# Hybrid decoder block on 8 cores: 16-wide blocks turned by VectorE instead of through memory

## The chip, the cores and the metric

One Trainium2 chip, all 8 of its cores, one program on each. The cores do not talk to each other. The metric is the time of one execution in device microseconds, which is that of the slowest core: 281.95 us as the median of 3 runs (281.35 to 283.2).

## What is computed

One layer of a decoder with 256 tokens of width 1024, everything in float32. Its input is normalised and projected; two token mixers work side by side (a gated delta rule, "GDN", and a sparse attention, "NSA"); their outputs are gated, mixed and added to the input; a feed-forward layer with 16,384 experts follows (PEER: each of 8 heads picks 16 experts per token, and gathers their rows).

The part that matters here is the triangular system of the delta rule:

```python
a_mat = jnp.where(strict, jnp.einsum('bhnid,bhnjd->bhnij', k_beta, k) * decay, 0.0)
tri = a_mat + jnp.eye(c, dtype=a_mat.dtype)
u = lax.linalg.triangular_solve(tri, v * beta[..., None], left_side=True, lower=True, unit_diagonal=True)
```

and, behind the mixers, the merge and the choice of experts:

```python
x = x + (sigmoid(gA) * yA + sigmoid(gB) * yB) @ W_o
x = x + PEER(rms_norm(x, norm_ffn))      # top-k over product keys, gather u and v of each expert
```

## The kernel before

**Split.** Each core owns 32 tokens (QN). It computes keys and values of all tokens up to its own, as a window of 256, and queries, gates and experts for its 32 alone. The program is the same on every core.

**Weights.** 78 tiles of 512 KB are streamed into a ring of 18 slots by SyncE, in the order of use; six tiles (LATE) go to free places of the arena instead. A refill waits until TensorE has used the slot's last tile (`tiles_used`, which counts them in order). The constants T_K, T_NK, T_MERGE and so on are a tile's place in the stream. SyncE works its queue strictly in order, so whatever it waits for holds every later refill. Between refills it also carries the bias table to memory and back (L358 to L364), half of the scatter of the blocks (L329, L368), their load (L371), and the eight transfers of the return (L334, L377).

**Order.** There is no planner: each engine's instructions are written out in one order, tied by semaphores, and each engine waits in line. PSUM is eight banks, assigned by hand, so an evacuation also frees a bank for a later product.

**The inverse.** For each of the 8 heads and both halves of 128 tokens, `AT` holds the strictly upper triangular matrix (transposed). The inverse is built in `TT` by doubling: first the sixteen-wide diagonal blocks, then 32, 64 and 128. For the first step VectorE solves all blocks at once (L1292 to L1310) with one block on each of the 128 partitions: 8 positions along the diagonal x 2 halves x 8 heads. In `AT` a block lies across 16 partitions, so it must be brought onto one partition. `blocks_out` (L329) writes the diagonal blocks of `AT` to memory, four of the eight from SyncE and four from ScalarE; SyncE loads them as `Ub` (128 x 256, L371). The solution `Tb` is written to memory by ScalarE (L982) and SyncE puts it into `TT` with eight transfers (`blocks_in`, L334). TensorE then turns the blocks (transposes of `TT`, L647), and goes on with products against `AbT` (a masked copy of `AT`, VectorE's L1287) and `TT`, up to 128. Between the dependent steps of this stand projections of the values (`v_tile`).

**Around it on TensorE.** Keys, the four NSA projections (T_NK), queries, compression of keys and values (`compress`, which reads `kcbd`, made by VectorE's `compressed`, L1281), the output gate Z, and the merge gates in four blocks of four tiles (`rows` with T_MERGE and T_MERGE2, each followed by `to_columns`). Two of the four stand ahead of the inverse, two inside it, behind the last value tile. Behind the inverse come the delta rule, the branch outputs, W_o, the expert queries and keys. VectorE picks the experts; POOL starts a gather for each of 32 (head group, rank) slots (L1642), 128 rows of 8 KB each, and VectorE, ScalarE and TensorE work on them as they land.

In VectorE's queue the solution stands ahead of the query convolution (L1319 to L1325), of the bias, and of the scores' evacuation (L1337).

## Time and profile before

| what | value |
|---|---|
| median of 3 runs | 281.95 us |
| profiled execution, its own time | 284.38 us |
| its span on the slowest core (5) | 282.6 us |
| spans of the 8 cores | 271.8 to 282.6 us |
| PE / DVE / ACT / POOL busy | 195.2 / 145.3 / 70.9 / 54.2 us |
| DMA | 78.88 MB, mean 279 GB/s |

The page's chain of waits gives PE 42%, DMA 27%, DVE 15% and issue 10% of the span. The span is what the core took from its first to its last instruction; the execution's time is about 1.8 us longer. PE is TensorE, DVE is VectorE, ACT is ScalarE, SP is SyncE. In the timelines "idle" is the time for which the engine stood still just ahead of the piece, and the arrow names what released it. The granted clock is a share of 2.4 GHz: 1.00 is 2.4, 0.50 is 1.2.

### The profile page before, as it was taken

Reading aid. Unit: us, or ns where it says so; the run is one execution under the profiler, and the core shown is the slowest. Engines: PE = TensorE matmul, PEld = TensorE weight load, DVE = VectorE, ACT = ScalarE, POOL = GpSimd, SP = SyncE. Lnnn points to the kernel's source line nnn. Section 1 sums busy time; section 2 is a strip of 40 time slices with the busy share of each in tenths; the row PEclk is TensorE's granted clock in tenths of the full one; section 3 lists DMA queues with packets and bytes.
Section 4 is the critical chain, followed back from the end, with each engine's and each line's share of the span. In section 5 each row is a group of like instructions: output and inputs, shape, how many; then the busy total and the mean of one; then the engine's idle time right before and its main releaser. Section 6 shows DMA issues by size and latency. Waiting matters only on the chain.

```text
span 282.6 us, 5589 instructions; the slowest of 8 cores (271.8 to 282.6 us)
## 1 busy us (share of the span) xinstructions
PE 195.2 (69%) x2303; PEld 141.7 (50%) x2303; DVE 145.3 (51%) x409; ACT 70.9 (25%) x185; POOL 54.2 (19%) x56
## 2 busy tenths in 40 slices
PE   8799998995859999989998888134302644333333
PEld 8678977873647999869996677000000100000000
DVE  2416555949903326353033327764798864454462
ACT  4412284212442354432031101150202110000003
POOL 3700000000001200000000012727400884454000
PEclk9999999999795799996569979755555555555555
DMA  6999985859979997984575971999999999999990
GB/s 186 299 308 333 331 305 191 243 176 366 314 179 369 341 299 235 313 232 148 174 274 180 294 293 19 331 292 324 341 341 351 333 351 337 350 346 346 343 360 19
DMA packets 22538, 78.88 MB, mean 279 GB/s; under 512 B 6557, under 2 KB 7589, under 8 KB 18544
## 3 DMA queue, kind: packets, MB, share of 16 engines
q1 hardware_dynamic: 15840, 43.96, 47.6%
q0 software_dynamic: 4912, 33.87, 34.9%
q10 hardware_dynamic: 1760, 0.69, 1.1%
q8 instruction: 18, 0.29, 0.5%
q14 instruction: 8, 0.07, 0.1%
HBM read 78.11 MB, written 0.40 MB: 278 GB/s over the span
## 4 chain that ended last, share of the span: by engine, by line
PE 42%; DMA 27%; DVE 15%; issue 10%; ACT 2%; POOL 2%; ACTq 0%; SPq 0%; DVEq 0%; POOLq 0%
PE ps L391 37%; DMA arena<-in_experts,arena 20%; DMA arena<-in_x 2%; DMA arena<-in_tokw 2%; DMA u_scratch<-arena 2%; POOL arena L1642 1%; DVE arena L1301 1%; PE ps L647 1%; PE ps L414 1%; DMA arena<-u_scratch 1%; PE ps L732 1%; DVE arena L1266 1%; DVE arena L1200 1%; DVE arena L1501 1%; DVE arena L1499 1%
## 5 line engine op out<-in xcount | busy, mean ns | idle before, releaser
L391 PE MATMUL ps<-arena 128*32 128x256 f32 (+9 forms) x628 | 76.5, 427 | 50.1 <-DVE arena L1567 42.0
L391 PEld LDWEIGHTS ps<-arena 128*32 128x32 f32 (+4 forms) x628 | 45.7, 167 | 77.5 <-DVE arena L1567 66.2
L391 PE MATMUL ps<-ring,arena 128*32 128x128 f32 (+3 forms) x960 | 41.1, 313 | 29.6 <-DVE arena L1567 16.7
L391 PEld LDWEIGHTS ps<-ring,arena 128*32 128x32 f32 (+1 forms) x960 | 29.9, 126 | 38.6 <-DVE arena L1567 20.2
L1582 DVE CUSTOM_DVE_ANT_0 arena<-arena 128x1024 f32<-128x1024 f32 x28 | 34.3, 1223 | 21.3 <-DMA arena<-in_experts,arena 21.3
L391 PE MATMUL ps<-arena,ring 128*128 128x256 f32 x192 | 43.7, 382 | 0.2 <-ACT arena L926 0.2
L1642 POOL DMA_INDIRECT arena<-in_experts,arena x28 | 36.2, 1292 | 36.0 <-PE ps L391 20.4
L391 PEld LDWEIGHTS ps<-arena,ring 128*128 128x128 f32 x192 | 35.9, 191 | 5.5 <-issue 0.5
L1134 ACT ACTIVATE arena<-arena 128x1 f32<-128x1 f32 x32 | 6.5, 203 | 69.6 <-DVE arena L1582 69.6
L1200 DVE SCALAR_TENSOR_TENSOR arena<-arena,small 128x256 f32<-128x256 f32 x24 | 11.6, 484 | 13.5 <-ACT arena L926 12.9
L894 ACT ACTIVATE arena<-ps 128x128 f32<-128x128 f32 (+1 forms) x17 | 4.8, 282 | 43.9 <-PE ps L391 43.9
L1567 DVE SCALAR_TENSOR_TENSOR arena<-cst,arena 128x32 f32<-128x32 f32 x32 | 8.1, 252 | 8.6 <-ACT arena L1134 8.6
L1623 POOL MEMSET xt<- 128x512 f32 x1 | 0.5, 525 | 57.3 <-PE ps L391 57.3
L1630 POOL COPY arena<-arena 128x1024 f32<-128x1024 f32 x1 | 1.2, 1165 | 51.5 <-DVE arena L1475 51.5
L1208 DVE SCALAR_TENSOR_TENSOR arena<-arena 128x256 f32<-128x256 f32 (+1 forms) x10 | 4.0, 398 | 7.4 <-ACT arena L1032 5.5
L1355 DVE COPY arena<-ps 128x128 f32<-128x128 f32 x5 | 1.4, 289 | 12.3 <-PE ps L414 12.3
L1642 POOL DMA_INDIRECT ring<-in_experts,arena x3 | 3.8, 1268 | 15.6 <-PE ps L391 15.1
L925 ACT ACTIVATE arena<-ps 128x256 f32<-128x256 f32 x8 | 3.1, 384 | 14.7 <-PE ps L391 14.7
L414 PE MATMUL ps<-cst,arena 128*128 128x128 f32 x18 | 6.0, 343 | 0.0
L1582 DVE CUSTOM_DVE_ANT_0 arena<-ring,arena 128x1024 f32<-128x1024 f32 x4 | 4.9, 1223 | 1.8 <-DMA ring<-in_experts,arena 1.7
L1176 DVE TENSOR_TENSOR arena<-ps,par 128x512 f32<-128x512 f32 x4 | 2.8, 689 | 4.8 <-PE ps L441 4.8
L414 PEld LDWEIGHTS ps<-cst,arena 128*128 128x128 f32 x18 | 2.5, 146 | 4.4 <-issue 3.3
(260 smaller groups left out, 223.6 us busy)
## 6 DMA issues: line engine op xcount, KB each, us to landing
ring<-in_stream SPq DMA_DIRECT2D x72, 512.0 KB, 9.6
arena<-in_stream SPq DMA_DIRECT2D x6, 512.0 KB, 8.5
arena<-in_tokw SPq DMA_DIRECT2D x2, 592.0 KB, 5.1
arena<-in_x SPq DMA_DIRECT2D x2, 512.0 KB, 5.0
arena<-in_experts,arena POOLq DMA_INDIRECT x28, 19.2
cst<-in_consts ACTq DMA_DIRECT2D x1, 281.0 KB, 9.5
arena<-bias_scratch SPq DMA_DIRECT2D x4, 64.0 KB, 2.1
msk<-in_masks POOLq DMA_DIRECT2D x1, 144.0 KB, 6.8
```

Of the source, the lines that this page charges most:

```text
L391: return pe.matmul(o, lhsT, rhs, start=start, stop=stop, skip_group_check=True)
L414: m = pe.transpose(bank(b, j * P, P), rowbuf[:, group % 2, j * P:(j + 1) * P], ident)
L647: m = pe.transpose(bank(g, q * P, P), TT[:, i, h0 + q, :], ident)
L732: m = pe.transpose(bank(2 * i, q * P, P), convv[:, q, i * P:(i + 1) * P], ident)
L894: act.activation(rowbuf[:, group % 2, 0:n], bank(b, 0, n), ACT.Copy, scale=scale)\
L925: act.activation(dst[:, n, TAPS - 1:], bank(b, 0, T), ACT.Copy)
L1134: act.activation(gelu[:, n:n + 1], dots[:, n:n + 1], ACT.Gelu_apprx_tanh).then_inc(sem("gelu_done"), 1)
L1200: m = stt(out=dst[:, n, :], in0=src[:, n, j:j + T], scalar=taps[:, w0 + TAPS * n + j:w0 + TAPS * n + j + 1], in1=dst[:, n, :], op0=ALU.mul ...
L1208: return stt(out=out, in0=half_tanh, scalar=1.0, in1=half, op0=ALU.add, op1=ALU.mult)
L1567: stt(out=La[:, n % 2, :], in0=own_of, scalar=gelu[:, n:n + 1], in1=gate_f[:, n:n + 1].broadcast_to([P, QN]), op0=ALU.mult, op1=ALU.mult)\
L1582: dve.tensor_tensor_reduce(prod, gslot[n % GSLOTS][:, 0:D], hrow, 1.0, 0.0, ALU.mult, ALU.add, dots[:, n:n + 1]).then_inc(sem("dots_done"), 1)
L1642: pool.indirect_dma_start(gslot[n % GSLOTS], None, experts, bass.IndirectOffsetOnAxis(ap=eidx[:, n:n + 1], axis=0))\
```

## The change

The blocks are no longer taken through memory. Four VectorE transposes of 32 partitions (a band holds two blocks) write `turned`, 128 x 512; two masked operations pick from it, for each partition, the one block of its pair, as `Ub`. After the same solution one transpose of 128 x 512 turns `Tb` back, written twice, and POOL multiplies it by the mask into `TT`, one operation for each band. `turned` lies where `convk` was and `Sb` will be, so the scores' evacuation now waits for POOL.

With it, much is moved. POOL takes `compressed` (both) and `AbT` from VectorE, and the four reads of the bias table from SyncE; ScalarE takes the table's write. SyncE only refills the ring. Two blocks of merge gates (8 tiles) come forward, ahead of the last two NSA projections; the other two stand where the first two stood; ScalarE copies out the gates of the first two. The value tiles go behind the merge gates; the first is projected ahead of the turn, the others in halves between the dependent steps of the inverse. The value transposes go behind the last product of the inverse. The LATE tiles are other ones.

```diff
-T_NK = T_K + N_K
-T_Q = T_NK + N_NK
+T_NK = (4, 5, 14, 15)
+T_MERGE = (6, 10, 32, 36)
+T_Q = T_NK[-1] + 1
...
-T_MERGE = T_Z + N_Z
-T_V = T_MERGE + N_MERGE // 2
-T_MERGE2 = T_V + N_V
-T_B = T_MERGE2 + N_MERGE // 2
+T_V = T_MERGE[3] + N_MERGE // 4
+T_B = T_V + N_V
...
+        BAND = 2 * BLK
+        turned = at(10404, 2 * BLK * BLK)
+
+        def block_columns(full, band):
+
+            rows = slice(BAND * band, BAND * band + BAND)
+            return full.rearrange("p i h (b s c) -> p b c s (i h)", b=4, s=2)[rows, band]
+
...
             for n in range(N_TILES):
...
-                if n == NSLOT + T_NK:
-
-                    sp.wait_ge(sem("am_evac"), 4)
-                    for b in range(NBLK // 2):
-                        blocks_out(sp, b)
-                    sp.wait_ge(sem("U_out"), 16 * NBLK)
-                    sp.dma_start(Ub, u_scratch).then_inc(sem("U_in"), 16)
-                if n == NSLOT + T_CMP + 1:
-
-                    sp.wait_ge(sem("Tb_out"), 16)
-                    sp.wait_ge(sem("zeroed"), 2)
-                    for b in range(NBLK):
-                        blocks_in(sp, b)
...
-            project_part(6, T_NK + 1, 4, KT).then_inc(sem("tiles_used"), 1)
-            project(4, T_NK + 2)
-            project(2, T_NK + 3)
+            project_part(6, T_NK[1], 4, KT).then_inc(sem("tiles_used"), 1)
+            rows(7, T_MERGE[0], own_h)
+            rows(4, T_MERGE[1], own_h)
+            to_columns(7, G_MERGE[0])
+            pe.wait_ge(sem("am_evac"), 2)
+            project(0, T_NK[2])
+            to_columns(4, G_MERGE[1])
+            project(2, T_NK[3])
+            pe.wait_ge(sem("merge_folded"), 1)
...
+            v_tile(0)
+
+
+            pe.wait_ge(sem("T16_in"), 4)
             for g in range(4):
...
-            v_tile(0)
+            pe.wait_ge(sem("pc_in"), 2)
+            probs_turned(0)
+            v_tile(1, 0, 4)
...
-            rows(6, T_MERGE2, own_h)
+            v_tile(2, 4)
...
-            pe.wait_ge(sem("gates_fold"), 4)
-            rows(6, T_MERGE2 + 4, own_h)
...
@@ VectorE
-            compressed(0)
-            for g in range(4):
-                i, h = g // 2, slice(HP * (g % 2), HP * (g % 2) + HP)
-                tt(AbT[:, i, h], AT[:, i, h], over(level, HP), ALU.mult).then_inc(sem("AbT_ready"), 1)
-
-
-            dve.wait_ge(sem("U_in"), 16)
+            for band in range(4):
+                m = dve.transpose(turned[BAND * band:BAND * band + BAND, :], block_columns(AT, band))
+            link(m)
+            halves = turned.rearrange("p (c b r) -> p b r c", c=BLK, b=2)
+            link(ts(Ub3, halves[:, 0], group_of[:, 0:1], None, ALU.mult))
             dve.wait_ge(sem("zeroed"), 5)
+            link(stt(out=Ub3, in0=halves[:, 1], scalar=group_of[:, 1:2], in1=Ub3, op0=ALU.mult, op1=ALU.add))
...
+            dve.transpose(turned, Tb3.rearrange("p r c -> p c r").unsqueeze(2).broadcast_to([P, BLK, 2, BLK]))\
+               .then_inc(sem("solved"), 1)
...
-            compressed(1)
             dve.wait_ge(sem("BT_in"), 1)
+            dve.wait_ge(sem("T16_in"), 4)
...
@@ POOL
+            compressed(0)
+            for g in range(4):
+                i, h = g // 2, slice(HP * (g % 2), HP * (g % 2) + HP)
+                pool.wait_ge(sem("am_evac"), 2 * i + 2)
+                pool.tensor_tensor(AbT[:, i, h], AT[:, i, h], over(level, HP), ALU.mult).then_inc(sem("AbT_ready"), 1)
+            pool.wait_ge(sem("AbT_ready"), 4)
+            compressed(1)
+
+            pool.wait_ge(sem("solved"), 1)
+            for band in range(4):
+                rows = slice(BAND * band, BAND * band + BAND)
+                pool.tensor_tensor(TT.rearrange("p i h (b s c) -> p b (i h) s c", b=4, s=2)[rows, band],
+                                   turned[rows, :].rearrange("p (c s n) -> p n s c", c=BLK, s=2),
+                                   group_of[rows, :].unsqueeze(1).unsqueeze(3).broadcast_to([BAND, 2 * H, 2, BLK]),
+                                   ALU.mult).then_inc(sem("T16_in"), 1)
+                pool.wait_ge(sem("T16_in"), band + 1)
```

## Rows read from the trace of the kernel before

**Rows 1.** List of cores: span and mean granted TensorE clock.

```profile
core 2: 273.2 us, clock 0.787
...
core 5: 282.6 us, clock 0.759
```

**Rows 2.** Chain of waits, core 5: start us, length us, what.

```profile
53.31 5.12 DMA u_scratch<-arena
58.45 2.29 DMA arena<-u_scratch
...
253.57 19.88 DMA arena<-in_experts,arena
```

**Rows 3.** Core 5 by stretches: length, busy of each engine, clock, DMA share, GB/s.

```profile
13.00:39.00 26.00, 25.96 (x139) 22.15 (x140) 12.13 (x44) 8.48 (x28) 0.58 (x2) 1.00 1.00 332
70.00:76.00 6.00, 5.57 (x127) 4.19 (x127) 5.87 (x15) 2.93 (x5) 0.00 (x0) 0.72 0.98 311
76.00:91.00 15.00, 10.76 (x185) 8.78 (x184) 3.54 (x15) 5.00 (x20) 0.19 (x1) 0.79 0.89 275
129.00:146.00 17.00, 17.00 (x149) 15.49 (x150) 4.14 (x7) 3.60 (x6) 0.00 (x0) 0.50 0.56 188
182.00:282.00 100.00, 35.51 (x272) 6.80 (x272) 59.05 (x156) 16.02 (x48) 36.25 (x27) 0.50 0.92 318
```

**Rows 4.** Timeline, POOL, core 5: start, length, line, operation [idle before].

```profile
91.30 1.04 POOL L1624 TENSOR_TENSOR arena<-arena,small 128x512 f32<-128x512 f32 x1
...
173.01 1.07 POOL L1642 DMA_INDIRECT arena<-in_experts,arena  x1 [9.54 <-DVE arena L1513]
```

**Rows 5.** Timeline, PE, core 5, 50 to 92 us.

```profile
50.17 8.90 PE L391 MATMUL ps<-arena,ring 128*128 128x256 f32 x40
59.00 5.56 PE L391 MATMUL ps<-ring,arena 128*64 128x256 f32 x96
...
66.75 0.33 PE L414 MATMUL ps<-cst,arena 128*128 128x128 f32 x1
70.43 1.50 PE L391 MATMUL ps<-arena 64*128 64x256 f32 x8 [3.35 <-DVE arena L1330]
...
84.62 1.87 PE L391 MATMUL ps<-ring,arena 128*32 128x128 f32 x27 [3.18 <-issue]
...
91.36 3.65 PE L647 MATMUL ps<-cst,arena 128*128 128x128 f32 x16 [0.68 <-DVE arena L1373]
```

**Rows 6.** Timeline, PE, core 5, 92 to 138 us.

```profile
94.80 3.70 PE L391 MATMUL ps<-arena,ring 128*128 128x256 f32 x16
...
120.93 1.95 PE L391 MATMUL ps<-ring,arena 128*32 128x128 f32 x64
...
134.22 3.64 PE L391 MATMUL ps<-ring,arena 128*32 128x128 f32 x64
```

**Rows 7.** Timeline, DVE, core 5.

```profile
49.39 2.48 DVE L1266 TENSOR_TENSOR arena<-ps,arena 128x512 f32<-128x512 f32 x4 [0.65 <-PE ps L391]
...
60.76 0.18 DVE L1292 TENSOR_SCALAR arena<-arena 128x8 f32<-128x8 f32 x1 [3.77 <-DMA arena<-u_scratch]
...
67.79 0.30 DVE L1319 COPY arena<-ps 128x140 f32<-128x140 f32 x1
...
91.51 0.85 DVE L1385 TENSOR_TENSOR small<-small 128x6 f32<-128x6 f32 x1
```

**Rows 8.** Groups by form, DVE, core 5: count, busy us, mean ns, idle before.

```profile
L1200 DVE SCALAR_TENSOR_TENSOR arena<-arena,small 128x256 f32<-128x256 f32 x24 | 11.6, 484 | 13.5 <-ACT arena L926 12.9
...
L1287 DVE TENSOR_TENSOR arena<-arena,cst 128x512 f32<-128x512 f32 x4 | 2.5, 686 | 0.0
...
L1301 DVE TENSOR_TENSOR arena<-arena 128x512 f32<-128x512 f32 x2 | 2.2, 1079 | 0.1
```

**Rows 9.** Stretch of core 2, columns as in rows 3.

```profile
129.00:146.00 17.00, 15.82 (x276) 13.71 (x277) 7.25 (x18) 4.70 (x10) 0.00 (x0) 1.00 0.74 257
```

**Rows 10.** Timeline, PE, core 1: the turn of the blocks.

```profile
93.29 1.94 PE L647 MATMUL ps<-cst,arena 128*128 128x128 f32 x16 [0.68 <-DVE arena L1373]
```

More of the change, by code:

```diff
@@ L54 @@
 N_TILES = T_WQ + N_WQ + N_SK
-LATE = {T_OUT + j: NSLOT + j for j in range(4)}
+LATE = {T_WQ + j: NSLOT + j for j in range(4)}
 LATE.update({T_WQ + 6: NSLOT + 4, T_WQ + 7: NSLOT + 5})
@@ L711, in _ @@
                 m.then_inc(sem("T_done"), 1)
+            v_tile(3, 0, 4)
+            for i in range(TT_):
+                pe.wait_ge(sem("T_ready"), 7 + i)
+                for h in range(H):
+                    m = mm(ps[second, 1 + 2 * i, 64 * h:64 * h + 64], AT[first, i, h, second], Tm64[first, i, h, :],
+                           start=(h == 0))
+                m.then_inc(sem("Y_done"), 1)
+            v_tile(3, 4)
             pe.wait_ge(sem("pcT_evac"), 1)
@@ L739, in _ @@
                 m.then_inc(sem("YTT_done"), 1)
-            pe.wait_ge(sem("gates_fold"), 4)
-            rows(6, T_MERGE2 + 4, own_h)
+            pe.wait_ge(sem("silu_done"), N_K + 1 + N_V)
+            for i in range(TT_):
+                for q in range(HP):
+                    m = pe.transpose(bank(2 * i, q * P, P), convv[:, q, i * P:(i + 1) * P], ident)
+                m.then_inc(sem("tr_done"), 1)
             pe.wait_ge(sem("TT_ready"), 7)
@@ L1418, in _ @@
                 m.then_inc(sem("TT_ready"), 1)
-            values_conv(3)
-            values_silu(3)
-            fold(3, 6, mg[:, 8:12, :])
+            for n in (2, 3):
+                values_conv(n)
+                values_silu(n)
+            for i in range(TT_):
+                dve.wait_ge(sem("YTT_done"), 7 + i)
+                ts(TT[0:64, i, :, 64:P], ps[0:64, 4 + i, :].rearrange("p (h t) -> p h t", h=H), -1.0, None, ALU.mult)\
+                    .then_inc(sem("TT_ready"), 1)
             for i in range(TT_):
@@ L1718, in _layout @@
     pairs = np.concatenate(pairs)
-    by_columns(w_in, nk, T_NK)
+    for n in range(N_NK):
+        by_columns(w_in, nk[P * n:P * n + P], T_NK[n])
     stream[T_NQ:T_NQ + N_NQ] = by_rows(w_in[:, q0 + pairs])
@@ L1722, in _layout @@
     merge = by_rows(w_in[:, m0:m0 + 2048])
-    stream[T_MERGE:T_V], stream[T_MERGE2:T_B] = merge[:8], merge[8:]
+    for n in range(4):
+        stream[T_MERGE[n]:T_MERGE[n] + 4] = merge[4 * n:4 * n + 4]
     v_cols = [ar(kv0 + ((b * 2 + 1) * G) * DH, kv0 + ((b * 2 + 1) * G) * DH + P) for b in (1, 2)]
@@ L1775 @@
     scratch = nc.dram_tensor("bias_scratch", (H, N_BIAS), F32, kind="Internal").ap()
-    u, t = [nc.dram_tensor(n, (P, BLK * BLK), F32, kind="Internal").ap() for n in ("u_scratch", "t_scratch")]
-    build(nc, bias_scratch=scratch, u_scratch=u, t_scratch=t, out=out, **aps)
+    build(nc, bias_scratch=scratch, out=out, **aps)
     maps = [{"in_" + k: v for k, v in {**shared, **mine}.items()} for mine in own]
```

203 lines of the change are left out of this document (91 added, 112 removed).

## The prediction

> **What bounds the kernel now.** I read the list of cores first: the time is that of core 5, span 282.6 us; core 2 does the same work in 273.2 [rows 1]. Next the end of the chain of waits [rows 2]: it is gathers of expert rows, some 20 us each from issue to landing, and the stretches show the DMA queues 92% busy at 318 GB/s from 182 us on, while PE is idle for two thirds [rows 3]. That stage starts with the first gather on POOL at 173.01 us [rows 4] and takes 282.6 - 173.0 = 109.6 us. Nothing of the change touches it, so I take it as a constant, and the question is how much sooner the first gather comes.
>
> Ahead of it PE bounds: in its timeline from 50 us on [rows 5, 6] nearly all pieces touch. What is lost there is this. First, 3.35 us of idling before the scores at 70.43, ended by VectorE's L1330 [rows 5]. VectorE is late because the blocks go through memory: its product `AT` is complete at 49.39 + 2.48 = 51.87, the scatter takes 5.12 us, the load 2.29, and the solution starts at 60.76, after 3.77 us of waiting for that load, and runs to 67.79 [rows 2, 7]. Second, waits called "issue", for which the profile shows no cause, as the 3.18 us ahead of 84.62 [rows 5]. Third, TensorE's clock: on average it stands at 0.72 and 0.79 in 70 to 91 us, which is about 9.7 us at 1.2 GHz, behind the idle times that end at 70 and 84 us; and at 0.50 from 129 to 146 us, where PE was busy throughout and where core 2 keeps 1.00 [rows 3, 9]. No wait of PE in these rows is for a tile of the weight stream, so a SyncE that only refills is worth nothing by itself.
>
> **What the change removes, adds and moves.** I sum on core 5, from 50.17 us, where the projections after the block products begin.
>
> *Up to the turning of the blocks (line 647).* PE keeps the projections (8.90), the query products (5.56) and the small work behind them, to 66.75 + 0.33 = 67.1, so 2.6 [rows 5]. From 70 to 91 us it is busy 5.57 + 10.76 = 16.33 us [rows 3]; with 3.4 and 6.3 us of it at half clock (the missing 0.28 and 0.21, doubled), that is 16.33 - 4.85 = 11.5 us at 2.4 GHz. Added are two gate blocks at 1.95 each, as the one at 120.93 [rows 6], and their two turn-overs, 0.33 each as at 66.75 [rows 5]. Sum: 8.9 + 5.56 + 2.6 + 11.5 + 3.9 + 0.66 = 33.1. I keep the other idling of this stretch, 20.9 - 16.3 = 4.6 us (mostly issue waits), because nothing in the change addresses it; I drop the 3.35, and with it the first fall of the clock, which it preceded; the second I drop too, as a choice (it is in rival b). That gives 50.17 + 37.7 = 87.9. The first value tile now stands ahead of the turn, 3.70 [rows 6]: the turn starts at 91.6, against 91.36 [rows 5]. This stretch shows no gain of its own, but carries 8.3 us more work.
>
> *From there to the first gather.* Before: 173.01 - 91.36 = 81.65. Gone are the value tile (3.70), two gate blocks, 1.95 and 3.64 (the latter at half clock) [rows 6], their turn-overs, 0.66, and the turn itself runs at full clock, 1.94 as on core 1 [rows 10] instead of 3.65: 11.66 in all. The value tiles are cut in halves and put between dependent steps, but PE did not idle there before, so I give nothing for that. 70.0 are left, and the first gather comes at 161.6, 11.4 us sooner. A core without the late fall gains some 1.7 us less (1.95 for 3.64), but starts ahead of core 5.
>
> *VectorE.* Four transposes of 32 x 512 elements, two operations of 128 x 256, the old solution, one transpose of 128 x 512. No row has a VectorE transpose. Below it stands the plain product of 128 x 512, 0.69, above it the one with spread operands, 1.08 [rows 8]. I take 0.69, since a transpose reads each element once as the plain product does. Then 51.87 + 4 x 0.69 + 2 x 0.48 (L1200's 128 x 256 [rows 8]) + 7.03 + 0.69 = 63.3 us; by the upper end 65.3. PE ends the small work behind the query products at 50.17 + 8.9 + 4.6 + 5.56 + 2.6 = 71.8, so PE no longer waits for the solution; this cover is 6 to 8 us. The Trainium skill ("VectorE: DVE Perf Modes", section "The three transpose paths") has a 128 x 128 bf16 transpose at 311 ns; an estimate by four times that is 1.24 us for 512 columns, which would put the solution at 66.1, inside the same cover.
>
> *POOL.* It takes the compression sums (4 of 64 x 240, twice), `AbT` (4 of 128 x 512) and the four spreads into `TT`. Its one row of that kind is 1.04 for 128 x 512 [rows 4], where VectorE's L1287 has 0.69 [rows 8]. The sums scale to about 0.55 each. POOL works on them between 45 and 58 us, when nobody needs them: the compression product is due near 70, `AbT` near 96. The spreads cost 4 x 1.04 = 4.2 after the solution; at the upper end each is dearer by VectorE's ratio of spread to plain, 1.08 / 0.69 x 1.04 = 1.63, in all 6.5. So `TT` is filled between 67.5 and, behind a late solution at 67.8, 74.3. VectorE's score step, which now waits for it, is due at 73; behind it on VectorE stand the maxima and the query rows, which ACT and PE want. Up to 1.3 us is at stake.
>
> What POOL does to VectorE: a VectorE product of six elements at 91.51 took 0.85 us, and ended at 92.36 with POOL's two-operand product of 91.30 + 1.04 = 92.34 [rows 4, 7]. So POOL's work until 58 can hold the first steps of the solution by up to 2.5 us (to 65.8, with dear transposes 67.8). A rule says the same against this change: in the Trainium skill ("SBUF — State Buffer", section "SBUF: two separate sides") a VectorE operation with two SBUF inputs and a GpSimd one exclude each other for a whole instruction; by it the solution ends near 66, without it at 63.3. By that rule, the trace agrees at 91.51.
>
> *Queues.* SyncE refills as tiles are used. A tile of 0.524 MB takes 1.58 us at 332 GB/s [rows 3]. If tile 22 lands by 53, tile 39, the last gate tile ahead of the values, lands at 53 + 17 x 1.58 = 80; PE wants it near 86. The bias table's write moves to ACT and its four reads to POOL, ahead of 45 us where POOL is idle; the bias is due at 70. ACT loses four scatters and the return's write, and gains two evacuations.
>
> The sum: 282.6 - 11.4 = 271.2 of span, 284.38 - 11.4 = 273.0 for the profiled execution. That execution lies 2.4 us above the median of the runs shown, 281.95, so the forecast is 281.95 - 11.4, **270.5 us**.
>
> **Rivals.** (a) *The late fall goes too.* With fewer idle times ahead, core 5 may keep 1.00 from 129 to 146 us as core 2 does [rows 3, 9]. Of these 17 us, 3.64 are counted; half of the rest is 6.7 more. Then the cores that gain less set the end, and I give 265. Against it: PE was busy through all of the fall, so idle time alone did not make it.
> (b) *Issue waits grow.* The gate blocks are many short instructions in a row, and the 3.18 stands in such a block [rows 5]. Moved ahead and packed, they could wait as long twice more, with POOL's 1.3 us, and bring the second fall of the clock back: 277.5.
> (c) *Nothing is gained.* The exposed part of the trip was only 3.35 us, the return was covered (the turn at 91.36 was released by L1373 [rows 5]), and new waits of PE for its own evacuations in the changed order eat the rest: 281.5.
> (d) *Slower: the granted clock in the inverse.* From the turn on, the small products sit closer to each other than before. A fall of 17 us, as in 129 to 146 [rows 3], costs 8.5; two more of them between 92 and 125 us cost 17: 270.5 + 17 = 287.5. It decides from 14.2 us lost, 28 us at half clock. Against it: from 95 to 120 us the same products ran here at full pace, 1.95 for the block at 120.93 [rows 6], and the means over the whole span are 0.759 and 0.787 [rows 1].
>
> **How the numbers follow.** Forecast 0.55, (a) 0.18, (b) 0.13, (c) 0.07, (d) 0.07. The range leaves out (c) and (d), and the best of (a): from 263 (a, 2 us better) to 278.5 (b, and 1 us of VectorE's upper bounds). Within 1%, 279.1 to 284.8, about what a measurement can't tell from no change: 0.07, from (c). Slower by more: 0.06, from (d). Faster by more: 0.87.
>
> **What would show it.** In the profile after, the solution starts near 56 us with no wait for a DMA and ends between 63 and 66; the score products no longer wait for VectorE; the turn starts near 91.6 behind the first value tile; POOL's first gather is at 161 to 162, and the stage behind it still takes 109 us. The prediction is wrong if POOL's spreads take over 3 us each, if PE waits for stream tiles between 75 and 90 us, or if the clock falls where it did not.

## The result, and the profile after

Over 11 runs each, in turns on the same chip, the changed kernel takes 285.0 us in the median (283.71 to 290.8), the kernel before 281.95; the ratio is 1.0086, 95% interval 1.0055 to 1.0117. The change makes the kernel slower by 0.9%; 270.5 us had been forecast, and the range ended at 278.5. (Ratios and intervals leave out executions in a slower state, told by a lower clock or longer spans on one die of the chip; medians do not, and the profiles of a_few4 and a_shift below are of such executions.) Its profiled execution took 284.12 us, against 284.38 before; the two agree by chance, so I read stages and not totals.

First the list of cores, and from the page the line of DMA packets and the queue of the stream.

```profile
core 3: 282.3 us, clock 0.776
...
core 5: 271.8 us, clock 0.788
```

```profile
DMA packets 17706, 78.36 MB, mean 278 GB/s; under 512 B 2173, under 2 KB 2693, under 8 KB 13712
...
q8 instruction: 18, 0.29, 0.4%
...
PE 47%; DMA 26%; DVE 12%; issue 10%; ACT 2%; POOL 2%; SPq 0%; DVEq 0%; POOLq 0%
...
ring<-in_stream SPq DMA_DIRECT2D x72, 512.0 KB, 14.9
```

The slowest core is now 3. The small packets of the trip through memory are gone (17,706 packets, 22,538 before). But a tile of the stream now takes 14.9 us from issue to landing; the page of before has 9.6 in this place. SyncE, which waits for nothing but free slots now, keeps a longer queue ahead of the DMA engines.

What the title says works. The timeline of VectorE on core 3 after the change:

```profile
58.49 4.41 DVE L1267 STREAM_TRANSPOSE arena<-arena 32x512 f32<-32x512 f32 x4
62.94 0.77 DVE L1270 TENSOR_SCALAR arena<-arena,cst 128x256 f32<-128x256 f32 x1
63.74 0.93 DVE L1272 SCALAR_TENSOR_TENSOR arena<-arena,cst 128x256 f32<-128x256 f32 x1
64.71 0.53 DVE L1273 TENSOR_SCALAR arena<-arena 128x8 f32<-128x8 f32 x1
...
72.04 1.04 DVE L1296 STREAM_TRANSPOSE arena<-arena 128x512 f32<-128x512 f32 x1
...
75.93 0.30 DVE L1303 COPY arena<-ps 128x140 f32<-128x140 f32 x1 [2.53 <-PE ps L387]
```

`AT` is complete at 57.17 + 1.29 = 58.5 (its last row is shown further down), the solution starts at 64.71, 6.2 us later, and no wait for a DMA stands in between (before: 3.77 us of it, and 8.9 us from `AT` to the solution [rows 7]). VectorE then waits 2.53 us for TensorE: the solution is off the path that sets the end. The timeline of TensorE on the same core:

```profile
76.61 1.09 PE L364 MATMUL ps<-ring,arena 128*32 128x64 f32 x62
80.68 0.27 PE L364 MATMUL ps<-ring,arena 128*32 128x64 f32 x2 [2.97 <-issue]
...
81.78 2.08 PE L364 MATMUL ps<-arena 64*128 64x256 f32 x8 [0.43 <-issue]
...
84.88 4.59 PE L364 MATMUL ps<-ring,arena 128*32 128x64 f32 x128
...
95.57 1.07 PE L364 MATMUL ps<-ring,arena 128*32 128x128 f32 x30 [2.29 <-issue]
...
99.88 6.14 PE L364 MATMUL ps<-arena,ring 128*128 128x256 f32 x16
105.85 1.91 PE L634 MATMUL ps<-cst,arena 128*128 128x128 f32 x16
```

Ahead of the score products (now at 81.78) the 3.35 us behind VectorE of [rows 5] are gone, and 2.97 + 0.43 us of "issue" stand there instead. A second such wait, 2.29 us, ends at 95.57 and a fall of the clock follows: the first value tile takes 6.14 us against 3.70 [rows 6]. The turn starts at 105.85. In stretches of core 3 (columns as in [rows 3]):

```profile
82.00:95.00 13.00, 11.13 (x251) 8.66 (x251) 5.33 (x13) 6.29 (x18) 0.00 (x0) 0.78 0.98 336
95.00:105.00 10.00, 9.43 (x73) 7.85 (x74) 5.33 (x20) 1.46 (x6) 2.57 (x3) 0.66 1.02 333
...
129.00:146.00 17.00, 16.11 (x191) 14.22 (x192) 7.49 (x16) 5.66 (x12) 0.00 (x0) 1.00 0.38 139
182.00:282.00 100.00, 35.53 (x272) 6.84 (x272) 58.69 (x153) 14.85 (x46) 35.17 (x26) 0.50 0.92 314
```

The clock is 0.78 and 0.66 from 82 to 105 us, and 1.00 from 129 to 146 us, where core 5 had 0.50 before [rows 3]. The stage of the gathers looks as before. The timeline of POOL on core 3:

```profile
49.48 3.05 POOL L1612 TENSOR_TENSOR arena<-arena,par 64x240 f32<-64x240 f32 x4 [11.37 <-ACT arena L948]
56.89 4.99 POOL L1622 TENSOR_TENSOR arena<-arena,cst 128x512 f32<-128x512 f32 x4 [4.37 <-DVE arena L1263]
61.96 3.24 POOL L1612 TENSOR_TENSOR arena<-arena,par 64x240 f32<-64x240 f32 x4
73.23 5.86 POOL L1629 TENSOR_TENSOR arena<-arena,cst 32x512 f32<-32x512 f32 x4 [8.03 <-DVE arena L1296]
...
171.36 1.09 POOL L1655 DMA_INDIRECT arena<-in_experts,arena  x1 [10.22 <-DVE arena L1490]
```

The first gather comes at 171.36 here; the slowest core of before had 173.01 [rows 4].

For the comparison of kernels I take means over the eight cores of one profile each, between the first product with a stream tile (20 to 25 us) and the first gather. "Issue" and "for VectorE" are TensorE's idle times by what the timeline names ahead of its pieces; "low clock" is the sum over the stretches of (1 - granted clock) x length; "the rest" is what is left when all idle time and the low clock are taken off.

| us, mean of 8 cores | before (two profiles) | after (two profiles) |
|---|---|---|
| idle, issue | 6.7, 7.1 | 10.8, 12.4 |
| idle for VectorE | 8.2, 6.8 | 4.6, 4.9 |
| low clock | 10.1, 7.6 | 7.0, 8.2 |
| the rest of this span | 121.1, 121.8 | 122.9, 122.9 |
| `AT` complete to turn | 38.2, 37.0 | 45.1, 44.8 |
| turn to first gather | 76.5, 75.0 | 67.7, 70.8 |
| first gather at | 168.1, 165.4 | 167.5, 170.4 |
| first gather to end | 109.2, 109.05 | 110.35, 110.05 |

What TensorE no longer waits for VectorE (some 3 us) it waits for "issue" (4 to 5 us more).

### The profile page after: what moved, and what is told of

It reads as the page before. It is cut to its first block, busy times and chain, and to the rows that moved or that the text cites. A ratio compares the mean times of both kernels' runs of the same rounds, so it can differ in the third digit from the quotient of the medians.

```text
span 282.3 us, 5585 instructions; the slowest of 8 cores (271.8 to 282.3 us)
## 1 busy us (share of the span) xinstructions
PE 191.3 (68%) x2303; PEld 136.1 (48%) x2303; DVE 147.3 (52%) x402; ACT 70.5 (25%) x187; POOL 72.8 (26%) x76
## 2 busy tenths in 40 slices
DMA packets 17706, 78.36 MB, mean 278 GB/s; under 512 B 2173, under 2 KB 2693, under 8 KB 13712
## 4 chain that ended last, share of the span: by engine, by line
PE 47%; DMA 26%; DVE 12%; issue 10%; ACT 2%; POOL 2%; SPq 0%; DVEq 0%; POOLq 0%
PE ps L364 43%; DMA arena<-in_experts,arena 21%; DMA arena<-in_tokw 3%; DMA arena<-in_x 2%; POOL arena L1655 1%; PE ps L387 1%; PE ps L634 1%; DVE arena L1194 1%; DVE arena L1478 1%; DVE arena L1476 1%; DVE arena L1479 1%; DVE small L1248 0%; ACT L943 0%; DVE arena L1466 0%; DVE arena L1508 0%
## 5 line engine op out<-in xcount | busy, mean ns | idle before, releaser
L364 PE MATMUL ps<-arena 128*32 128x256 f32 (+9 forms) x628 | 73.6, 422 | 52.2 <-DVE arena L1544 43.9
L364 PEld LDWEIGHTS ps<-arena 128*32 128x32 f32 (+4 forms) x628 | 42.0, 159 | 81.7 <-DVE arena L1544 68.1
L364 PE MATMUL ps<-ring,arena 128*32 128x128 f32 (+3 forms) x960 | 38.0, 298 | 29.4 <-DVE arena L1544 16.1
L364 PE MATMUL ps<-arena,ring 128*128 128x256 f32 x192 | 47.2, 399 | 0.2 <-ACT arena L912 0.2
L364 PEld LDWEIGHTS ps<-ring,arena 128*32 128x32 f32 (+1 forms) x960 | 27.7, 120 | 38.1 <-DVE arena L1544 19.6
L364 PEld LDWEIGHTS ps<-arena,ring 128*128 128x128 f32 x192 | 37.0, 199 | 6.4 <-issue 0.7
L1612 POOL TENSOR_TENSOR arena<-arena,par 64x240 f32<-64x240 f32 x8 | 5.8, 727 | 11.9 <-ACT arena L948 11.4
L1629 POOL TENSOR_TENSOR arena<-arena,cst 32x512 f32<-32x512 f32 x4 | 5.6, 1407 | 8.3 <-DVE arena L1296 8.0
L1597 POOL DMA_DIRECT2D arena<-bias_scratch x4 | 2.2, 563 | 17.1 <-DMA bias_scratch<-arena 17.1
L1622 POOL TENSOR_TENSOR arena<-arena,cst 128x512 f32<-128x512 f32 x4 | 5.0, 1276 | 4.4 <-DVE arena L1263 4.4
## 6 DMA issues: line engine op xcount, KB each, us to landing
ring<-in_stream SPq DMA_DIRECT2D x72, 512.0 KB, 14.9
```

What stands on the lines that cost most here:

```text
L364: return pe.matmul(o, lhsT, rhs, start=start, stop=stop, skip_group_check=True)
L1612: pool.tensor_tensor(kcbd[rows, s, 16 * a:16 * a + 16, g, 0:NCMP], src[:, :, a:a + NCMP], each(pe_cols, NCMP), ALU.add).then_inc(sem("kcbd ...
L1622: pool.tensor_tensor(AbT[:, i, h], AT[:, i, h], over(level, HP), ALU.mult).then_inc(sem("AbT_ready"), 1)
L1629: pool.tensor_tensor(TT.rearrange("p i h (b s c) -> p b (i h) s c", b=4, s=2)[rows, band], turned[rows, :].rearrange("p (c s n) -> p n s c ...
```

## The experiments

**What "issue" is.** TensorE's 2,303 matmuls and 2,303 weight loads are 4,606 instructions, and its queue q8 moved 18 packets, 0.29 MB, above: one packet of 16 KB for every 256 instructions. Counted by the matmuls that stand ahead of them, nearly all issue waits over 0.5 us are at 596, 723, 850, 1,099, 1,225, 1,732 and 1,859, give or take one (the kernel before has none at 850 and 1,099, and no core has them all): 126 or 127 apart, or close to a multiple of that, which with the weight loads is some 256 instructions. And they end behind a packet. The DMA answer for two short stretches of core 3 after the change, 78 to 78.7 us and 92.9 to 93.5 us:

```profile
q1 hardware_dynamic: 58, 0.23, 91.3%
q8 instruction: 1, 0.02, 8.3%
...
q1 hardware_dynamic: 58, 0.21, 87.7%
q8 instruction: 1, 0.02, 9.4%
```

The pieces above resume at 80.68 and 95.57, 2.0 to 2.7 us behind. Of the 78 issue waits over 0.5 us between 50 and 185 us in the first profiles of both kernels, 77 end 2.2 to 3.5 us behind the start of such a packet. They are TensorE waiting for its own instructions. The one left over, of 4.92 us, stands behind the first gather. The Trainium skill ("Runtime: NRT & Kernel Launch", section "Instruction fetch mechanics") says that the sequencer fetches blocks of 256 instructions over a DMA queue of its own while it runs the one before, and that crossing into a new block costs little; the blocks agree with the trace, the cost does not, and the measurement decides: 2.97 us at 80.68.

Three theories of why they grew. **A, backlog:** the block's packet waits on the DMA engines behind the stream's packets. **B, place:** the waits belong to places of the program, as a semaphore would that the profile doesn't show. **C, cover:** a block has a time of its own, and what changed is that no other wait hides it. First the depth of the stream, in both kernels, and the title's part by itself.

```diff
                 elif n >= NSLOT:
                     sp.wait_ge(sem("tiles_used"), occupant(n) + 1)
+                if n >= NSLOT:                 # a_few4; n - 2 in a_few2, b_few2, n - 6 in a_few6
+                    sp.wait_ge(sem(f"slot{place(n - 4)}_in"), arrivals(n - 4))
                 sp.dma_start(slot(n), stream[n]).then_inc(...)
```

> The changed kernel, with one thing added: SyncE issues refill n only once tile n-4 has landed, so at most four tiles are in flight (6.3 us of work for the queues). Theory A, backlog: SyncE now refills eagerly (a tile lands 14.9 us after its issue, 9.6 before), PE's own instruction fetches queue up behind it, so the issue waits after 50 us grew from 7.0 to 11.4 us in the mean of the cores and the clock fell behind them. It expects issue waits at 7 us or less, and 276 to 280 us. Theory B, place: the waits come from what stands at PE's fetch boundaries in the new order (short instructions in a row). It expects the waits at 10 to 12 us still, and 284 to 287 us.

> As the run with four in flight, but two (refill n waits for tile n-2). Two tiles are 3.2 us of transfer, about the latency of one, so the stream itself may lose some rate. Theory A expects the issue waits to be the shortest of all, 3 to 5 us, and 276 to 282 us, depending on whether PE comes to wait for tiles. Theory B expects the issue waits at 10 us or more, and 285 to 290 us.

> The kernel before, with the same limit of two tiles in flight. Theory A expects its issue waits (7.0 us in the mean) to shrink to about 4 and the time to go to 277 to 280 us. Theory B expects 282 us or slightly more.

b_turn is the kernel before with the transposes, the two masked operations, POOL's spreads, `AbT` and `compressed` of the changed one; tiles, order and bias path stay.

```diff
+            for band in range(4):
+                m = dve.transpose(turned[BAND * band:...], block_columns(AT, band))
-            dve.wait_ge(sem("U_in"), 16)
...
-            act.dma_start(t_scratch, Tb).then_inc(sem("Tb_out"), 16)
+            dve.transpose(turned, Tb3.rearrange(...)).then_inc(sem("solved"), 1)
...
-                if n == NSLOT + T_NK:          # and the same for T_CMP + 1
-                    sp.wait_ge(sem("am_evac"), 4)
```

> The kernel before, with the turning of the blocks of the changed one (VectorE transposes, spreads on POOL, compression sums and AbT on POOL), but with the stream, the order of PE and the bias table as before. It tells the part in the title from the reordering. Theory A: SyncE is freed here too, so the backlog deepens in 60 to 90 us; the 3.35 us wait of PE goes; 280 to 283 us. Theory B: the turning gains its 1.5 to 3 us (VectorE's solution ends at about 66 instead of 67.8, clock falls less) and the loss sits in the new order: 278 to 280 us.

| kernel | ratio to before, 95% | us, tile to landing | us, issue waits after 50 us |
|---|---|---|---|
| before, both profiles | | 9.6, 10.8 | 6.8, 7.2 |
| after, both profiles | 1.0086 (above) | 14.9, 15.5 | 11.4, 13.3 |
| a_few4 | 0.9972 (0.9931 to 1.0014) | 6.6 | 8.1 |
| a_few2 | 1.0779 (1.0704 to 1.0854) | 5.1 | 1.7 |
| b_few2 | 1.1071 (1.101 to 1.1132) | 5.2 | 0.3 |
| b_turn | 1.014 (1.0069 to 1.021) | 10.8 | 8.0 |

I call the last column fetch waits; it also holds the few issue waits that are not fetches (further down). They follow the stream, as A has it, but with two in flight TensorE waits for tiles instead, which costs far more. From a_few2's list of waits on core 5 (who waited for whom, us in total, times, longest):

```profile
PE ps L366 <- DMA ring<-in_stream: 36.0, 16, 6.9
```

So these two don't separate A from C. In a_few4 some cores wait for tiles too, core 3 by 4.52 us in one place.

b_turn, 1.4% slower, shows a loss with nothing moved on TensorE; both theories had expected 283 us at most, and the median is 285.35. Its TensorE, core 3, still waits for VectorE ahead of the scores:

```profile
74.73 2.08 PE L371 MATMUL ps<-arena 64*128 64x256 f32 x8 [3.30 <-DVE arena L1293]
```

The mean of the cores is 2.8 us here, against 4.5 and 3.2 in the two profiles of before. So the new way of the blocks by itself does not free TensorE of this wait; in the changed kernel it is gone because two gate blocks stand ahead of the scores as well. The second round:

> Edit: the kernel before, with SyncE issuing a refill only when the tile four places ahead has landed. Theory A: the fetch waits of TensorE fall from 7.0 us a core to 3 to 5, the tiles take 5 to 7 us from issue to landing instead of 9.6, but SyncE still stands at the scatters and loads, so the tiles behind them come later too; the time is 279 to 283 (ratio 0.99 to 1.005). Theory B (the backlog is not what counts, the places of the code are): fetch waits stay at 7 us, and the time is that of before or up to 2% more through late tiles.

> Edit: the changed kernel, with SyncE issuing a refill only when the tile six places ahead has landed. Theory A: fetch waits between those of four in flight (8.1 us) and of no limit (11.4), 9 to 10; the waits for tiles that four in flight brought (up to 4.5 us on one core at 93 us) mostly gone; the time 280 to 282.5, ratio 0.99 to 1.00 to the kernel before. Theory B: same as the changed kernel without a limit, 284 to 286.

b_few4 came out at 1.0024 (0.9967 to 1.008), fetch waits 6.1 us, tiles 7.1 us to landing: the limit alone gives the kernel before nothing. a_few6: 1.0088 (1.0024 to 1.0153), tiles 9.6 us, fetch waits 11.5, above what A expected. Its tiles land as soon as those of before and its fetch waits are still those of the changed kernel, so the depth of the queue between 9.6 and 14.9 us is not what made them grow. How busy the DMA engines are does differ: from 60 to 80 and from 80 to 100 us their share is 0.88 and 0.90 before, 0.98 and 1.00 after, 0.99 and 1.00 in a_few6 (means of 8 cores). Next the count of instructions.

```diff
             awake(16)
+            tiny(16)                           # 16 matmuls of 8 columns on the cleared tile
...
             turned(1, 4)
+            tiny(16)
             by_token(0, 0).then_inc(sem("tok_done"), 1)
```

> Edit: the changed kernel, with 32 more matmuls of 8 columns on the cleared tile in two stretches in which TensorE waits anyway (after its first warm-up and before the second half of the token projections); they shift every later instruction of TensorE by half a block of 256. Theory A: the waits without a releaser stay at the same count of matmuls from the start (about 600, 727, 854, 1107, 1234, 1741, 1868) and so move to other places of the program, 64 records earlier; their sum stays within 9 to 13 us a core. Theory B (they belong to places of the code, as a semaphore that the profile does not show would): they stay in front of the same lines, and their counts grow by 64. The time under A may go either way by up to 3 us (other places, another cover): 282 to 287; under B 285 as before.

The waits stayed at the counts 723, 850, 1,226, 1,732 and 1,859, in front of other lines than before. Two kinds moved along with their lines, so they are no fetches: the 0.43 us before the scores, from 599 to 663, where it is 0.7 to 0.8, and a wait of some 7 us behind the first gather, at 2,031 on one or two cores of some profiles and here at 2,095 on one. With the 4.92 us named above, they make 1.0 of the 11.4 us of the changed kernel and 1.3 of the 13.3 in its second profile. All issue waits of a_shift came to 8.9 us, just under the 9 to 13 that A had said. In a_shift's timeline of core 5 the two of the first stretch now stand at:

```profile
81.84 2.29 PE L364 MATMUL ps<-ring,arena 128*32 128x64 f32 x88 [0.83 <-issue]
...
88.95 1.06 PE L364 MATMUL ps<-ring,arena 128*32 128x128 f32 x27 [3.27 <-issue]
```

For the waits at these counts B falls. The time was 1.0114 (1.0013 to 1.0214), not to be told from the changed kernel's. Then POOL:

```diff
             pool.wait_ge(sem("zeroed"), 6)
-            compressed(0)
             for g in range(4):                 # AbT
...
             pool.wait_ge(sem("AbT_ready"), 4)
+            compressed(0)
             compressed(1)
```

> Edit: the changed kernel, with GpSimd's first group of compressed blocks (4 additions, 3.0 to 3.3 us) moved from ahead of its A-times-level products to behind them, so that it no longer runs while VectorE scales the key rows. Theory A (backlog in the queues of the stream delays TensorE's instruction fetches): the key rows are scaled 0.6 to 0.7 us sooner on every core (first stream product to key transposes 26.7 us again, not 27.4), the fetch waits stay at 10 to 13 us a core in the mean, and the time falls by 0.5 to 1 us, to about 284. Theory B (the lost time is contention of GpSimd with VectorE over the whole solution): the stretch from the end of A to the turn shrinks from 45.1 us towards 41 as well, and the time falls by 3 us or more, to 281 or less.

What it undoes is seen in VectorE's timelines on core 3, after the change and in a_pool:

```profile
49.61 0.61 DVE L1249 TENSOR_SCALAR small<-small 128x16 f32<-128x16 f32 x1
50.25 0.25 DVE L1250 RECIPROCAL small<-small 128x16 f32<-128x16 f32 x1
50.54 0.45 DVE L1251 TENSOR_TENSOR small<-small 128x16 f32<-128x16 f32 x1
...
57.17 1.29 DVE L1263 TENSOR_TENSOR arena<-ps,arena 128x512 f32<-128x512 f32 x2 [0.42 <-PE ps L364]
```

```profile
49.38 0.17 DVE L1249 TENSOR_SCALAR small<-small 128x16 f32<-128x16 f32 x1
49.59 0.25 DVE L1250 RECIPROCAL small<-small 128x16 f32<-128x16 f32 x1
49.88 0.18 DVE L1251 TENSOR_TENSOR small<-small 128x16 f32<-128x16 f32 x1
```

POOL's sums start at 49.48 after the change, and the operations of 16 elements beside them take 0.61 and 0.45 us instead of 0.17 and 0.18. First stream product to key transposes is 27.4 us on average after, 26.7 before and in a_pool. But the ratio stays at 1.0081 (1.0029 to 1.0133), with 13.3 us of fetch waits: 0.7 us sooner, and lost in the spread of the fetches.

**Taking the load away.** Half the partitions of each refill (from the nineteenth tile on, as the ring has 18 slots) first:

```diff
-                sp.dma_start(slot(n), stream[n])...
+                some = slice(0, P if n < NSLOT or n in LATE else P // 2)
+                sp.dma_start(slot(n)[some], stream[n][some])...
```

> Edit: the changed kernel, but from the eleventh tile or so on (every refill of the ring) only the first 64 of 128 partitions of a tile are moved; the products read the other 64 as an earlier tile left them, so the output is not the reference's. The same instructions run on every engine, and no tile can come late. Theory A (the instruction blocks of TensorE wait behind the stream's packets): the waits without a releaser after 50 us fall from 11 us a core to 4 or less, and since nothing takes their place the idle time of TensorE from 50 us to the first gather falls from 14 to under 9; the first gather starts 6 to 10 us sooner (mean 158 to 162), the time falls to 273 to 279. Theory C (a block of instructions takes its time whatever else moves, and two tiles in flight only hid it behind waits for tiles): fetch waits stay at 9 to 12 us and the time at 283 to 286.

> Edit: the kernel before, with the same halved refills (other 64 partitions of a tile stay as an earlier tile left them, so the output is not the reference's). Theory A: fetch waits from 7.0 us to 2 or less, and the way of the blocks through memory is shorter too (emptier queues); the time 271 to 277. If A holds and the title's part is what the prediction made of it, the changed kernel is then ahead: with the load off, its time should be 2 to 8 us below this one. Theory C: 280 to 282, and the changed kernel stays above it.

Neither did what I meant: the fetch waits are 7.8 us in a_half and 4.7 in b_half, less than in the full kernels and more than A had said (4 and 2 or less). A stretch of a_half, core 6 (columns as in [rows 3]):

```profile
76.00:80.00 4.00, 3.57 (x107) 2.75 (x109) 2.85 (x6) 2.79 (x6) 1.40 (x2) 1.00 1.05 212
```

64 partitions move at 212 GB/s with the DMA share at 1.05: half the bytes in the same engine time, so here the load stayed (from 100 to 120 us it fell, 0.34 against 0.91 after, means of 8 cores). The runs tell something else. TensorE's timelines of a_half and then b_half, core 6:

```profile
75.99 0.27 PE L365 MATMUL ps<-ring,arena 128*32 128x64 f32 x2 [0.49 <-issue]
76.20 0.33 PE L388 MATMUL ps<-cst,arena 128*128 128x128 f32 x1
76.95 1.13 PE L365 MATMUL ps<-arena 64*128 64x256 f32 x8 [0.43 <-issue]
...
86.32 1.65 PE L365 MATMUL ps<-ring,arena 128*32 128x128 f32 x25 [5.51 <-issue]
```

```profile
71.40 1.85 PE L392 MATMUL ps<-arena 64*128 64x256 f32 x8 [2.23 <-DVE arena L1331]
...
79.95 0.85 PE L392 MATMUL ps<-ring,arena 128*32 128x128 f32 x21 [2.92 <-issue]
```

In a_half TensorE used up the block between 75.99 and 80.8 and then waited 5.51 us for the next; on all eight cores this wait was 5.4 to 5.8 us. In b_half it is 2.92, since the 2.23 us for VectorE stand right at the start of the block ahead of it, while the next is on its way. From TensorE's arrival at the one block to its going on with the next it is 10.8 us in both (75.50 to 86.32, 69.17 to 79.95). That is C, in one place: the wait for the solution had covered a fetch. The ratios were 0.9893 (0.9822 to 0.9964) and 0.972 (0.9668 to 0.9771), the changed kernel again behind. Now the load in truth:

```diff
+                some = slice(0, 1024 if n < NSLOT or n in LATE else 128)
+                sp.dma_start(slot(n)[:, some], stream[n][:, some])...
```

> Edit: the changed kernel, but every refill of the ring moves only the first 128 of 1,024 columns of a tile, on all 128 partitions (64 KB in place of 512); the other columns stay as an earlier tile left them, so the output is not the reference's. In the run with half the partitions the DMA engines stayed busy (share 1.0 at 210 GB/s), so it took no load away; this one does (share under 0.4 between 60 and 120 us). Theory A (the blocks of TensorE's instructions wait behind the stream's packets): the waits without a releaser after 50 us fall from 10.8 us a core to 3 or less, from one such wait to the next (counts 600 to 727) it is under 6 us instead of 8.0, the first gather starts at 155 to 160 us in the mean and the time falls to 270 to 276. Theory C (a block has a time of its own, and a wait for data right behind the start of a block only hides it): waits stay at 7 us or more, 7 to 8 us from one to the next, time 279 or more.

> Edit: the kernel before with the same thin refills (the output is not the reference's). Theory A: fetch waits from 7.1 us to 2 or less; the time 268 to 275, and the changed kernel with thin refills is then level with it or ahead by up to 5 us, since its solution is not waited for. Theory C: waits 5 us or more, and the changed kernel stays level or behind.

Stretches of core 5, a_thin and then b_thin:

```profile
60.00:80.00 20.00, 19.22 (x373) 14.77 (x376) 17.14 (x44) 6.34 (x16) 7.17 (x6) 1.00 0.26 68
80.00:100.00 20.00, 20.00 (x242) 18.32 (x233) 9.60 (x30) 9.68 (x28) 2.57 (x3) 1.00 0.16 41
```

```profile
60.00:80.00 20.00, 18.92 (x467) 14.62 (x468) 15.91 (x41) 8.78 (x26) 0.00 (x0) 1.00 0.33 75
```

The fetch waits are gone: 0.75 us of issue waits a core in a_thin and 1.1 in b_thin (A had said 3 and 2 or less), and what is left is the wait of 0.6 to 0.8 us ahead of the scores (on 13 of the 16 cores it ends over 5.5 us behind the last packet) and in b_thin a second, of 0.48 us on every core. With them went nearly every fall of the clock (0.4 and 1.1 us). So without the stream's packets a block comes in time wherever it stands; what C calls a time of its own is the time that the load gives it. Whether the load holds it up on the DMA engines or in the memory, no run separates. The ratios are 0.9462 (0.9396 to 0.9527) and 0.9352 (0.9296 to 0.9408), and the first gather starts at 149.9 us in both. The changed kernel isn't ahead even here: its advantage has gone too. Nor does its deficit go with the fetch waits, so they tell why the gain did not come, and not surely why it is 0.9% behind. VectorE in b_thin, core 5:

```profile
58.65 0.17 DVE L1293 TENSOR_SCALAR arena<-arena 128x8 f32<-128x8 f32 x1 [0.71 <-DMA arena<-u_scratch]
```

Without a full stream the trip through memory is waited for by 0.71 us instead of 3.77 [rows 7]. Most of the wait for memory that the change removed and the fetch waits that it got were made by the same load.

**Spread, and a version that gains.**

> Edit: none, the kernel before once more, for a second profile of it. Both theories: ratio 1.000 within 0.4%, fetch waits 6 to 8 us a core, first gather at 167 to 169 us in the mean. What it tells: how far the last stretch (first gather to end, 109.2 us in the mean before, 110.3 after) moves between two profiles of one kernel; if by 1 us, its lengthening is not a cause.

> Edit: none, the changed kernel once more, for a second profile of it. All theories: ratio 1.005 to 1.012, fetch waits 10 to 12 us a core, PE idle for VectorE about 4 to 5 us, and TensorE's time from the first stream product to the first gather, less idle time and less what the low clock takes, 122 to 123 us (120.9 and 121.5 in two profiles of before). If that last figure comes out at 121, the extra 1.4 us is no cause.

The kernel before again: 1.0028 (0.9991 to 1.0066); the changed one: 1.0083 (1.0041 to 1.0126). Their profiles are the second numbers of the first table. The "rest" of the changed kernel is 122.9 both times, 1.0 to 1.8 us above before; and the last stretch 0.8 to 1.3 above.

> Edit: the changed kernel, with GpSimd's first compressed blocks behind its products with the levels (as in the earlier run) and SyncE issuing a refill only when the tile four places ahead has landed. Theory A: the two add: 281.5 less 0.7 us, 280 to 281.5, ratio 0.990 to 0.998 to the kernel before, key rows 26.7 us behind the first stream product, fetch waits 7 to 9 us. If they do not add, the gain of the limit was within the spread of the runs: 283 or more.

> Edit: the kernel before with the blocks turned by VectorE and GpSimd (order, bias path and early products as before; ratio 1.014 alone), plus GpSimd's first compressed blocks behind its products with the levels, plus SyncE's limit of four tiles in flight. Theory A: 1.014 less 0.7 us for the overlap and less 2 to 3 us for the limit: ratio 1.000 to 1.006, fetch waits 5 to 7 us instead of 8.2. If the ratio stays at 1.01 or more, the cost of the turning lies elsewhere than in fetches and the overlap.

a_pool4, with both edits on the changed kernel: 0.9962 (0.993 to 0.9995), fetch waits 8.2 us. b_turn4, the same two on b_turn: 0.9894 (0.9853 to 0.9934), 279.6 us where before had 281.94, and fetch waits 5.9 us; better than expected. Two more runs, one to repeat it and one without the limit:

> Edit: none to the kernel that came out at 0.989 of the kernel before (blocks turned by VectorE and GpSimd in the order of before, GpSimd's first compressed blocks behind its products with the levels, four tiles in flight), run once more. If its gain holds: ratio 0.985 to 0.994, fetch waits 5 to 7 us a core, first gather at 161 to 163.5 us in the mean. If it was the spread of a chip: 0.995 or more.

> Edit: the same kernel without the limit, every refill issued as soon as its place is free: the title's part alone, with GpSimd's first compressed blocks moved behind its products with the levels. Theory A (the stream's backlog holds TensorE's blocks of instructions back): fetch waits go back to 7.5 to 9 us a core and the ratio to 1.007 to 1.013, so that the limit is what gains. Rival: the move on GpSimd gained it, ratio under 1.000 here.

The repeat, on a slower chip (284.8 us where before had 286.8), gave 0.9937 (0.9891 to 0.9982), 6.2 us of fetch waits; without the limit (b_turnp) 1.0031 (0.9979 to 1.0083), 8.2 us, tiles 10.7 us to landing. So this kernel beats the one before by 0.6 to 1.1%, and the limit is what turns it: 8.2 to 6 us of fetch waits, and 10.1 to 7.2 and 5.8 us at the low clock. (The intervals of the repeat and of b_turnp still touch, at 0.998; that of the first run lies clear.) The limit did nothing for the kernel before, perhaps because there SyncE's own waits hold the stream back; that is argued, not shown.

## Why the prediction was wrong, point by point

- **The solution** moved as worked out, only later: 6.1 us from `AT` to its start on average (worked out: 3.7 on core 5), since the transposes of 32 x 512 take 1.10 us each and not 0.69 (upper end 1.08), and those operations on VectorE that ran beside POOL's products are stretched. As foreseen, the cover held this; the 3.35 us wait for VectorE is gone. It is the cover that removed it: with the new way of the blocks alone, 2.8 us (b_turn) and 3.6 us (b_turnp) of such a wait were left on average.
- **"I keep the other idling, 4.6 us, because nothing in the change addresses it"** is the step that failed. The waits behind it are fetches of instructions, whose delay hangs on the DMA load, and the change alters the load (DMA share 0.88 and 0.90 to 0.98 and 1.00 between 60 and 100 us). They grew from 6.8 to 11.4 us a core (7.2 to 13.3 in the second profiles), and how much of this is the load and how much the cover that went is not separated. One of them, 2.97 us at 80.68, stands just where the 3.35 us were. Right behind a block's start, a wait for data costs nothing extra as long as the fetch takes as long.
- **Dropping the first and second fall of the clock** failed with it. The idle times ahead of them stayed under another name, and the clock is at 0.78 and 0.66 where 1.00 was assumed. `AT` to turn was worked out as 39.7 us; it takes 45.1 on average. With the load off it takes 35.2 (a_thin), near the 35.1 of the sum without its 4.6 us of waits, so the order and the amounts of work were right and the 10 us are fetch and clock.
- **"A SyncE that only refills is worth nothing by itself"** looked for waits for tiles alone. Refilling without a limit costs something: it keeps the DMA engines full, and that delays what else uses them. The limit of four in flight takes the ratio from 1.0031 to 0.989 and 0.994, and from 1.0086 to 0.997 in the changed order; a limit of six gave nothing.
- **Turn to first gather**: 11.66 us less was worked out for core 5. There it came out larger (99.65 to 162.93, 63.3 us instead of 81.65), because its late fall went too, which was rival (a). But the other cores had had that fall in part or not at all; the mean of all went from 76.5 and 75.0 to 67.7 and 70.8 us, some 6.5 us, and the slowest of them set the time. For a core without that fall only the 1.7 us of one gate block had been taken off; the 1.71 us of the turn at full clock are not gained there either. The gain of one core was taken for that of all.
- **The gathers as a constant**: 109.2 before, 110.35 and 110.05 after, mean of 8 cores. But a_few4 has 108.7, a_pool4 109.3, and b_turn 110.8 and b_thin 110.4 are kernels of before's order; on the slower chip b_turnp and the repeat of b_turn4 have 112.3 and 112.9. It moves by about 1 us without a pattern that I can see, and with the chip; whether 0.5 us of the loss is here stays open.
- **POOL**: the spreads took 5.86 us for four (4.2 taken, 6.5 as upper end), `AbT` 1.25 us each (1.04), the sums 0.76 (0.55). `TT` is complete at 79.1 on core 3, before the scores' products end. The contention was weighed at the solution, and it came at the key rows, 0.7 us on every core, on the path, where I had written that POOL's early work is needed by nobody. The Trainium skill ("SBUF — State Buffer", section "SBUF: two separate sides") names those VectorE operations as held that read two inputs from SBUF or work over both ports. L1251 has two and agrees, 0.45 for 0.18; L1249 has one, and was held as well, 0.61 for 0.17; no run here shows by which ports it works.
- **Rival (b)**, "issue waits grow", named the mechanism, its place (the gate blocks) and the returning fall, but kept the forecast's other gains: 277.5. Its two further waits of 3.18 us are near the 4.6 to 6.1 us that came; but the first fall came back as well, and the stretch behind the turn gained less on the slowest cores. Its chance, 0.13, came from taking "issue" for a property of short instructions.

What stays open is why the changed kernel is slower and not level. With the fetch waits gone from both, it is still behind (0.9462 against 0.9352, with intervals that just overlap). The 0.7 us at the key rows did not show in the time when a_pool gave them back. The "rest" may be a part: 122.6 to 122.9 us in the profiles of the changed order with whole tiles (a_few2 left out), against 121.1 to 121.8 in those of before (in b_turn 121.6, in b_turnp 121.4, but 122.3 in one profile of b_turn4), for which no group of instructions that I compared accounts; with halved tiles the two orders are level in it (121.9 and 121.8), with thin ones 0.7 us apart. That b_turnp, at 1.0031, is better than b_turn, at 1.014, by more than the 0.7 us of the overlap is not certain, as the intervals overlap (1.0069 to 1.0083), and was not followed up.

## What to carry to other kernels

Before a wait is costed as gained, ask what would end last in its place: also the engine's own instruction blocks, whose boundaries are found by counting (here every 256 instructions, 126 to 127 matmuls) and whose arrival the DMA answer shows as a queue of its own. A DMA queue that is never short of work lengthens the way of everything beside it; when a tile takes much longer from issue to landing than the transfer needs and no engine waits for tiles, limit the tiles in flight, at a depth that is tried (on the changed kernel six did nothing, four gained 1.1%, two cost 7%; on the kernel before four gained nothing). And test an experiment that takes load away by the DMA share, not by the bytes.

## What the runs showed of the hardware that I had not expected

- TensorE's instructions come in packets of 16 KB, 256 of them; a stretch of short matmuls uses a block up in 4.9 us, while with a busy stream the next came 6 to 8 us behind the last (10.3 in a_half). An idle time for this is printed as "issue" and ends 2.2 to 3.5 us behind the start of the packet.
- A transfer to 64 of 128 partitions keeps the DMA engines as busy as one to all, at 212 instead of 336 GB/s.
- VectorE transposes of f32 in 32 x 32 squares: 1.10 us for 32 x 512, 1.04 us for 128 x 512.
- While POOL worked through 64 x 240 sums, a VectorE operation of 16 elements with a scalar took 0.61 us instead of 0.17.
- With the stream thinned to 64 KB a tile, everything up to the first gather took 150 us instead of 165 to 170: the stream costs some 15 us of it, though hardly a wait of TensorE is for a tile.
